# Probability scaling on VectorE, squares on ScalarE, and two reorderings in a two-block transformer kernel

## The chip, the cores and the metric

The kernel runs on one core of a Trainium2 chip. The metric is the device time of one execution in microseconds, median of the runs. Everything is fp32; products of TensorE that matter are made from split operands, see below.

## The reference, cut to what matters

Two different transformer blocks follow each other on x of 256 tokens by 1024 features, each with two layers. The first block has, per layer, half a swiglu feed-forward step (ffn1), a mixing step and another half feed-forward step (ffn2), each behind a root-mean-square norm:

```python
def rmsnorm(x, g):
    y = x32 * lax.rsqrt(jnp.mean(x32 * x32, axis=-1, keepdims=True) + EPS)
    return (y * g)
def window_attention(q, k, v, sinks):
    ...
    p = jnp.exp(s - m)
    p = p / (jnp.sum(p, axis=-1, keepdims=True) + jnp.exp(sink - m))
    o = jnp.einsum('bckgqs,bcskd->bcqkgd', p, vb)
```

Mixing adds up three branches: windowed attention with sinks, attention to a memory, and a gated linear recurrence. The second block has dilated attention beside an rwkv7 branch, and a mixture of 32 experts in 4 groups: softmax over the groups, softmax over the 8 experts of the best group, the two best of these.

```python
    grp_prob = jax.nn.softmax(hf @ w_group_router + b_group_router)
    grp_p, grp_idx = lax.top_k(grp_prob, 1)
    top_p, top_i = lax.top_k(jax.nn.softmax(sel_logits), 2)
    gates = grp_p * top_p / jnp.sum(top_p)
```

## The kernel before, in words

**Layout and split.** The residual is kept turned (`c.xT`: 128 partitions, 8 tiles of features, 256 tokens). Weights come as a stream of 1 MB chunks (`SLOT`s) through three raw buffers. For each chunk q ScalarE makes a rounded high part (`high`, L542, 128x2048) and VectorE the low part, raw less high (`low`, L690). TensorE multiplies high by high, high by low and low by high (`k_outer` L330, `down` L342: 48 matmuls of 128x256 a chunk). `high(q + 2)` and `low(q + 2)` are issued in slot q, by hand, in each engine's program; the buffer of chunk q is reused for q + 3. The inputs are split alike: `input_high` (L549, ScalarE, times the norm's gain) and `input_low` (L694, VectorE).

**Norms.** x isn't normed before the product. The product is made with the gained x, and 1/rms is multiplied in afterwards. Meanwhile GpSimd sums the squares: `x_squares` calls `first` and `more` (L2281, L2284, L2285) for four pairs of feature tiles, seven operations of 128x512. Slot 0 of a stage is followed on TensorE by `norm_sums` (L356, waits for `squares_in`) and slot 1 by `norm_spread` (L361); between them VectorE makes the inverse root (`norm_root`) with a root by ScalarE. There are seven such sums: at the start, and at the ends of ffn1, mix and ffn2 of both layers.

**Tails.** At each of these ends VectorE's `tail` adds the finished psum banks to x, pair by pair (L719, `x_ready`), and makes the next low inputs between; ScalarE's `tail` makes the high inputs, only at the ends of mix and ffn2. The end of ffn1 has inputs of its own (the memory first), and GpSimd's `gained` product (L2323) follows its sums.

**Attention in mix.** Five units per layer (`UNITS`; unit_slot(u) = 7 + 2u): scores on TensorE, `prepare` on VectorE (slot + 1), `exps` on ScalarE (slot + 1), `inverse` on VectorE (slot + 2: sink added, reciprocal, L800, L801), then GpSimd multiplies the 128x1024 probabilities by the reciprocals (L2328, `probs_ready`), then TensorE's `turn` (L424, behind the matmuls of slot + 2), copies by VectorE and ScalarE, `outs` in slot + 3. In VectorE's program `inverse` stands ahead of the `low(q + 2)` of its slot.

**Start.** ScalarE and VectorE split the eight inputs, then chunks 0 and 1. ScalarE then makes `t.rate` with an Exp and a Ln.

**Routing (`third_vector`, `third_scalar`, `third_pool`).** Row statistics; logits; the best group (`first_top`); its expert logits, less their maximum (L2041); ScalarE's exponentials of both softmaxes (L1963, L1965) behind two row products `rows_normed` (L1961); VectorE's low part of row tile 1 (L2044, `rows_split`), GpSimd's rows of tile 0 (L2129, L2131). Then the experts' choice and `assigned_ready` (L2057), five small matmuls (L1835 to L1839) that count places, `place1`, `select(0)`, and the gather of the rows for the first pair of experts. Expert weights are streamed by SyncE's queue into 7 and 6 buffers that are refilled as TensorE frees them.

The functions print below; they are quoted here only by name.

Of the kernel before, what the change touches and what calls it, by code (L numbers as in the profile page):

```python
# [7 lines left out]
F32 = mybir.dt.float32  # L8
ALU = mybir.AluOpType
# [168 lines left out]
def first_tensors(nc, c, x_at, xT_at):  # L178
# [29 lines left out]
    t.squares, t.sums, t.diag, t.r_bc, t.r_mem = take("squares", 512), take("square_sums", 512), take("diagonals", TT, P), take("inverse_rms", SEQ), take("memory_rms", SEQ)  # L208
    t.ones = take("all_ones", P)
# [70 lines left out]
def sync_program(nc, sp, c, m, a):  # L280
# [25 lines left out]
    for s in range(SLOTS2):  # L306
# [4 lines left out]
        if s == 6:  # L311
            sp.wait_ge(m["spread_read"], 9)
            for dst, name in ((t.bias, "bias"), (t.masks, "masks"), (t.head_ones, "head_ones"), (t.ident2, "ident2"), (t.lora, "lora"), (t.gup, "gup")):
                sp.dma_start(dst[:], a[name]).then_inc(m["second_here"], 16)

# [215 lines left out]
def scalar_program(nc, act, c, m):  # L531
# [18 lines left out]

    def tail(l, which, gain, dst):
        no = 3 * l + TAILS[which]
        for k in range(KT):
            if k % 2 == 0:
                act.wait_ge(m["x_ready"], 4 * no + k // 2 + 1)
            input_high(c.xT, k, gain, dst)
# [103 lines left out]

    act.wait_ge(m["x_here"], 48)
    for k in range(KT):
        input_high(c.xT, k, gain(0, "ffn1"), t.hsA)
    high(0)
    high(1)
    lam = t.par[:, :, PAR["lam"]]
    do(nc.scalar.activation(t.rate[:], lam, ACT.Exp, scale=-1.0))
    do(nc.scalar.activation(t.rate[:], t.rate[:], ACT.Ln, bias=1.0), m["rate_done"])
    for l in range(DEPTH):
        b0 = l * LAYER_SLOTS  # L670
        ffn(l, "ffn1", b0, t.hsA)
        mix(l, b0 + FFN_SLOTS)
# [7 lines left out]
def vector_program(nc, dve, c, m):  # L680
# [112 lines left out]
    def inverse(l, u):  # L793
# [7 lines left out]
        do(V.reciprocal(total, total), m["inverse_ready"])  # L801

# [113 lines left out]

    dve.wait_ge(m["x_here"], 48)
    for k in range(KT):
        input_low(0, "ffn1", c.xT, k, gain(0, "ffn1"), t.hsA)
    low(0)  # L920
    low(1)
    dve.wait_ge(m["rate_done"], 1)
# [1024 lines left out]
def third_scalar(nc, act, c, m):  # L1947
# [51 lines left out]
def third_vector(nc, dve, c, m, do):  # L1999
# [42 lines left out]
    dve.wait_ge(m["rows_in"], 4)  # L2042
    dve.wait_ge(m["rows_normed"], 2)
    V.scalar_tensor_tensor(t.xn[1][:, 1, :], c.x[:, 1, :], t.stat3[:, 2, 1:2], t.xn[0][:, 1, :].bitcast(F32), ALU.mult, ALU.subtract).then_inc(m["rows_split"], 1)  # L2044
# [15 lines left out]
    do(tt(one[:, 7], one[:, 5], one[:, 6], ALU.add))  # L2060
    do(V.reciprocal(one[:, 7], one[:, 7]))
    do(tt(one[:, 7], one[:, 7], one[:, 3], ALU.mult))
# [13 lines left out]
    do(V.tensor_copy(t.most[:], t.most_f[:]))  # L2076
    do(tt(e8[:, 2], e8[:, 2], e8[:, 1], ALU.mult))
# [192 lines left out]
def pool_program(nc, pool, c, m):  # L2270
# [18 lines left out]
    def x_squares(l, which):  # L2289
        first, more = squares(c.xT)  # L2290
        for b in range(4):
            if which is None:
                pool.wait_ge(m["x_here"], 48)
            else:
                pool.wait_ge(m["x_ready"], 4 * (3 * l + TAILS[which]) + b + 1)
            (more if b else first)(b)
# [22 lines left out]
    x_squares(0, None)  # L2319
    for l in range(DEPTH):  # L2320
        ffn(l, "ffn1")
        x_squares(l, "ffn1")
# [6 lines left out]
        x_squares(l, "mix")  # L2329
# [195 lines left out]
```

## Time and profile before

| | |
|---|---|
| runs | 2180.59, 2177.79, 2180.57 us; median 2180.57 |
| the profiled execution | 2180.74 us, its span 2179.0 us |
| TensorE busy | 2062.2 us (95%), 16420 matmuls |
| VectorE, ScalarE, GpSimd busy | 1123.6, 821.9, 274.5 us |
| granted TensorE clock, mean | 0.979 |
| moved | 470.65 MB |

The busy shares are means over stages of different kinds. The first block lies at about 0 to 1360 us, the second's attention and rwkv part to 1680, the routing to 1711 and the experts behind it. In the profile PE is TensorE, PEld its weight loads, ACT ScalarE, DVE VectorE, POOL GpSimd, SP the queue of transfers; the number in brackets in a timeline row is the idle time before it and who ended it.

### The profile page before, as it was taken

How to read it: one execution, taken by the hardware profiler on the slowest of the kernel's cores; microseconds unless marked ns; L12 is line 12 of the kernel's file. 1: busy time of each engine (PE TensorE's matmuls, PEld its weight loads, DVE VectorE, ACT ScalarE, POOL GpSimd, SP SyncE). 2: the span in 40 equal slices, each digit the busy share in tenths (PEclk: the TensorE clock that was granted, in tenths of full speed). 3: DMA queues.
4: the chain of work that ended last, by engine and by line, in shares of the span. 5: the costliest groups of instructions: out<-in, count | busy, mean ns of one | idle time of the engine just before them, and what ended most of it. 6: DMA issues, size and time to landing. Idle time of an engine off the chain costs nothing.

```text
span 2179.0 us, 36910 instructions
## 1 busy us (share of the span) xinstructions
PE 2062.2 (95%) x16420; PEld 1778.0 (82%) x16420; DVE 1123.6 (52%) x1264; ACT 821.9 (38%) x980; POOL 274.5 (13%) x129
## 2 busy tenths in 40 slices
PE   6999999999999999999999999999988899999997
PEld 6999889999999999889999999998878344444443
DVE  6565565676556555565686555657666211111111
ACT  4444345634334343346644434547023111111111
POOL 3312111002112212212002112011000000000000
PEclk9999999999999999999999999999989799999999
DMA  6555433454554555443454554533028699999994
GB/s 228 182 190 174 174 127 126 169 180 174 178 191 176 192 200 177 156 154 117 155 188 168 187 178 171 218 126 116 3 98 345 250 427 426 424 425 424 426 427 194
DMA packets 61697, 470.65 MB, mean 216 GB/s; under 512 B 11233, under 2 KB 12385, under 8 KB 13281
## 3 DMA queue, kind: packets, MB, share of 16 engines
q1 hardware_dynamic: 61536, 468.27, 56.4%
q8 instruction: 131, 2.15, 0.4%
q14 instruction: 30, 0.24, 0.0%
HBM read 467.20 MB, written 1.05 MB: 215 GB/s over the span
## 4 chain that ended last, share of the span: by engine, by line
PE 78%; DVE 8%; DMA 6%; ACT 4%; POOL 2%; issue 1%; SPq 0%; DVEq 0%; ACTq 0%; POOLq 0%
PE psum L330 40%; PE psum L342 13%; PE psum L1869 8%; DMA down<-in_experts_dram 6%; PE psum L1908 4%; DVE weights_low L690 2%; PE psum L1126 2%; ACT weights_high L542 2%; PE psum L1178 2%; PE psum L1850 1%; POOL probabilities L2328 1%; DVE inputs_a_low L694 1%; PE psum L1889 1%; PE psum L1025 1%; DVE inputs_b_low L694 1%
## 5 line engine op out<-in xcount | busy, mean ns | idle before, releaser
L542 ACT ACTIVATE weights_high<-weights_raw 128x2048 fp32r<-128x2048 f32 x246 | 470.3, 1914 | 717.8 <-PE psum L330 469.1
L690 DVE TENSOR_TENSOR weights_low<-weights_raw,weights_high 128x2048 fp32r<-128x2048 f32 x246 | 573.0, 2332 | 321.4 <-ACT weights_high L542 320.8
L330 PE MATMUL psum<-inputs_a_high,weights_high 128*128 128x256 f32 x1744 | 502.2, 288 | 22.4 <-DVE weights_low L690 20.7
L330 PE MATMUL psum<-inputs_a_low,weights_high 128*128 128x256 f32 x1744 | 494.9, 284 | 0.0
L330 PE MATMUL psum<-inputs_a_high,weights_low 128*128 128x256 f32 x1744 | 494.7, 284 | 0.0
L330 PEld LDWEIGHTS psum<-inputs_a_high,weights_high 128*128 128x128 f32 x1744 | 336.1, 193 | 29.5 <-DVE weights_low L690 21.6
L330 PEld LDWEIGHTS psum<-inputs_a_low,weights_high 128*128 128x128 f32 x1744 | 336.3, 193 | 0.5
L330 PEld LDWEIGHTS psum<-inputs_a_high,weights_low 128*128 128x128 f32 x1744 | 335.9, 193 | 0.0
L330 PE MATMUL psum<-inputs_b_high,weights_high 128*128 128x256 f32 x896 | 257.1, 287 | 2.4 <-DVE inputs_b_low L694 2.2
L330 PE MATMUL psum<-inputs_b_low,weights_high 128*128 128x256 f32 x896 | 255.3, 285 | 0.0
L330 PE MATMUL psum<-inputs_b_high,weights_low 128*128 128x256 f32 x896 | 255.2, 285 | 0.0
L1869 PE MATMUL psum<-gate_up,gathered 128*64 128x512 f32 x1024 | 228.4, 599 | 1.4 <-DVE gathered L2086 1.4
L342 PE MATMUL psum<-hidden_high,weights_high 128*128 128x256 f32 x704 | 198.4, 282 | 1.7 <-DVE hidden_low L750 1.7
L342 PE MATMUL psum<-hidden_low,weights_high 128*128 128x256 f32 x704 | 197.8, 281 | 0.0
L342 PE MATMUL psum<-hidden_high,weights_low 128*128 128x256 f32 x704 | 197.7, 281 | 0.0
L1869 PEld LDWEIGHTS psum<-gate_up,gathered 128*64 128x64 f32 x1024 | 76.3, 138 | 142.3 <-issue 140.5
L2306 POOL TENSOR_TENSOR gate_again<-gate_silu,inverse_rms 128x512 f32<-128x512 f32 x44 | 119.4, 2713 | 572.4 <-ACT gate_silu L574 572.4
L330 PEld LDWEIGHTS psum<-inputs_b_high,weights_high 128*128 128x128 f32 x896 | 173.9, 194 | 4.2 <-DVE inputs_b_low L694 3.4
L330 PEld LDWEIGHTS psum<-inputs_b_low,weights_high 128*128 128x128 f32 x896 | 173.8, 194 | 0.1
L330 PEld LDWEIGHTS psum<-inputs_b_high,weights_low 128*128 128x128 f32 x896 | 173.6, 194 | 0.0
L1908 PE MATMUL psum<-down,expert_hidden_turned 128*64 128x512 f32 x512 | 122.2, 626 | 15.9 <-DMA down<-in_experts_dram 14.3
L342 PEld LDWEIGHTS psum<-hidden_high,weights_high 128*128 128x128 f32 x704 | 132.6, 188 | 2.4 <-issue 2.4
(493 smaller groups left out, 2836.5 us busy)
## 6 DMA issues: line engine op xcount, KB each, us to landing
weights_raw<-in_stream_dram SPq DMA_DIRECT2D x245, 1024.0 KB, 4.8
gate_up<-in_experts_dram SPq DMA_DIRECT2D x64, 2048.0 KB, 26.9
down<-in_experts_dram SPq DMA_DIRECT2D x64, 1024.0 KB, 25.6
rel_bias<-in_bias_dram SPq DMA_DIRECT2D x1, 2304.0 KB, 8.0
memory_turned<-in_memT_dram SPq DMA_DIRECT2D x2, 1024.0 KB, 7.7
residual_turned<-in_xT_dram SPq DMA_DIRECT2D x1, 1024.0 KB, 6.9
out_dram<-output_rows SPq DMA_DIRECT2D x4, 256.0 KB, 2.4
gate_a_blocks<-in_wa_dram SPq DMA_DIRECT2D x4, 128.0 KB, 5.3
```

The lines of the kernel that those rows point to most:

```text
L330: last = nc.tensor.matmul(ps[:, bank, f * SEQ:(f + 1) * SEQ], x, y, start=(k == 0 and n == 0 and f == 0), stop=(k == kt - 1 and n == 2), s ...
L342: last = nc.tensor.matmul(ps[:, 4 + d // 2, d % 2 * SEQ:(d % 2 + 1) * SEQ], x, y, start=(first and n == 0 and f == 0 and d % 2 == 0), stop ...
L542: nc.scalar.activation(t.high[:, q % NBUF, :], t.raw[:, q % NBUF, :], ACT.Copy).then_inc(m["high_done"], 1)
L690: V.tensor_tensor(t.low[:, q % NBUF, :], t.raw[:, q % NBUF, :], t.high[:, q % NBUF, :].bitcast(F32), ALU.subtract).then_inc(m["split_done" ...
L694: V.scalar_tensor_tensor(dst[1][:, k, :], src[:, k, :], gain[:, k:k + 1], dst[0][:, k, :].bitcast(F32), ALU.mult, ALU.subtract).then_inc(m ...
L1025: last = mm(ps[:, bank, h * SEQ:(h + 1) * SEQ], x, y, start=(k == 0 and n == 0 and h == 0), stop=(k == KT - 1 and n == 2), skip_group_chec ...
L1126: last = mm(ps[rows(x), n % 2 * 4 + 2 * h + half, j * w:(j + 1) * w], left(h, half, j, x), rhs, start=True, stop=True)
L1178: last = mm(ps[:, bank0 + d // 2, d % 2 * SEQ:(d % 2 + 1) * SEQ], x, y, start=(first and n == 0 and f == 0 and d % 2 == 0), stop=(final an ...
L1850: last = mm(ps[:, 2 + n, :], t.sel[:, p % 2, h, :], x[:, h, n * 512:(n + 1) * 512], start=(h == 0 and i == 0), stop=(h == 1 and i == 1))
L1869: last = mm(out, t.xgath[:, k, e * SLOTS:(e + 1) * SLOTS], w, start=(k == 0), stop=(k == KT - 1))
L1908: last = mm(ps[e * SLOTS:(e + 1) * SLOTS, 2 + n, :], t.ehidT[:, half * 2 + f, e * SLOTS:(e + 1) * SLOTS], t.dn[g % DOWN_UNITS][:, w:w + 51 ...
L2306: G.tensor_tensor(t.gr[:], t.gated[:], t.r_bc[:].unsqueeze(1).to_broadcast([P, 2, SEQ]), ALU.mult).then_inc(m["gated_again"], 1)
```

## The change

1. Scaling: `inverse` on VectorE multiplies the probabilities straight behind its reciprocal; GpSimd's loop over five units is gone.
2. Squares: ScalarE squares each pair of x in one 128x512 activation (`square`) into four buffers; GpSimd adds three times. ScalarE's `tail` has a square behind each pair's inputs, and a new `tail` without inputs at the end of ffn1. The signal of `t.rate` is counted in the same semaphore.
3. Start: `high(0)` and `low(0)` come ahead of the inputs.
4. Routing: the two exponentials come ahead of the row products, the experts' one first; VectorE's row product goes behind the assignment, and the group's sum and reciprocals behind `select(0)`.

```diff
@@ first_tensors
+    t.squares_more = place("squares_more", [512], t.squares_at + 4096)
+def squared_before(no):
+    return 4 * no + (no > 0)
@@ scalar_program
+    def square(b):
+        dst = (t.sums[:], t.squares[:], t.squares_more[:], t.gs[:].rearrange("p f q -> p (f q)"))[b]
+        nc.scalar.activation(dst, c.xT[:, 2 * b:2 * b + 2, :].rearrange("p f q -> p (f q)"), ACT.Square).then_inc(m["squared"], 1)
     def tail(l, which, gain, dst):
         no = 3 * l + TAILS[which]
-        for k in range(KT):
-            if k % 2 == 0:
-                act.wait_ge(m["x_ready"], 4 * no + k // 2 + 1)
-            input_high(c.xT, k, gain, dst)
+        for b in range(4):
+            act.wait_ge(m["x_ready"], 4 * no + b + 1)
+            if dst is not None:
+                for k in (2 * b, 2 * b + 1):
+                    input_high(c.xT, k, gain, dst)
+            square(b)
...
+    high(0)
     act.wait_ge(m["x_here"], 48)
     for k in range(KT):
         input_high(c.xT, k, gain(0, "ffn1"), t.hsA)
-    high(0)
     high(1)
+    for b in range(4):
+        square(b)
...
         ffn(l, "ffn1", b0, t.hsA)
+        tail(l, "ffn1", None, None)
@@ vector_program
         do(V.reciprocal(total, total), m["inverse_ready"])
+        S = t.S[:, u % 2, :].rearrange("p (h s) -> p h s", h=H)
+        V.tensor_tensor(S, S, total.unsqueeze(2).to_broadcast([P, H, L]), ALU.mult).then_inc(m["probs_ready"], 1)
...
+    low(0)
     dve.wait_ge(m["x_here"], 48)
     for k in range(KT):
         input_low(0, "ffn1", c.xT, k, gain(0, "ffn1"), t.hsA)
-    low(0)
     low(1)
-    dve.wait_ge(m["rate_done"], 1)
+    dve.wait_ge(m["squared"], 5)
@@ third_scalar
+    act.wait_ge(m["logits_shifted"], 2)
+    A(t.e8[:, 1], t.e8[:, 1], ACT.Exp).then_inc(m["logits_exp"], 1)
+    A(t.g4[:, 1], t.g4[:, 1], ACT.Exp).then_inc(m["logits_exp"], 1)
     for h in range(TT):
         A(t.xn[0][:, h, :], c.x[:, h, :], ACT.Identity, scale=t.stat3[:, 2, h:h + 1]).then_inc(m["rows_normed"], 1)
-    act.wait_ge(m["logits_shifted"], 1)
-    A(t.g4[:, 1], t.g4[:, 1], ACT.Exp).then_inc(m["logits_exp"], 1)
-    act.wait_ge(m["logits_shifted"], 2)
-    A(t.e8[:, 1], t.e8[:, 1], ACT.Exp).then_inc(m["logits_exp"], 1)
@@ third_vector
-    dve.wait_ge(m["rows_in"], 4)
-    dve.wait_ge(m["rows_normed"], 2)
-    V.scalar_tensor_tensor(t.xn[1][:, 1, :], ...).then_inc(m["rows_split"], 1)
     dve.wait_ge(m["logits_exp"], 1)
-    do(V.tensor_reduce(one[:, 3], g4[:, 1], AX.X, ALU.add))
-    do(V.reciprocal(one[:, 3], one[:, 3]))
-    dve.wait_ge(m["logits_exp"], 2)
     do(V.tensor_reduce(one[:, 4], e8[:, 1], AX.X, ALU.add))
...
     do(last, m["assigned_ready"])
+    dve.wait_ge(m["rows_in"], 4)
+    dve.wait_ge(m["rows_normed"], 2)
+    V.scalar_tensor_tensor(t.xn[1][:, 1, :], ...).then_inc(m["rows_split"], 1)
...
     select(0)
...
+    dve.wait_ge(m["logits_exp"], 2)
+    do(V.tensor_reduce(one[:, 3], g4[:, 1], AX.X, ALU.add))
+    do(V.reciprocal(one[:, 3], one[:, 3]))
@@ pool_program
+    def x_squares(no):
+        for b, part in enumerate((t.squares[:], t.squares_more[:], t.gs[:].rearrange("p f q -> p (f q)")), 1):
+            pool.wait_ge(m["squared"], squared_before(no) + b + 1)
+            do(G.tensor_tensor(t.sums[:], t.sums[:], part, ALU.add), m["squares_in"] if b == 3 else None)
...
-        for u in range(5):
-            H, L = len(UNITS[u][1]), UNITS[u][2]
-            pool.wait_ge(m["inverse_ready"], 5 * l + u + 1)
-            S = t.S[:, u % 2, :].rearrange("p (h s) -> p h s", h=H)
-            G.tensor_tensor(S, S, t.stats[:, u % 2, 2, 0:H].unsqueeze(2).to_broadcast([P, H, L]), ALU.mult).then_inc(m["probs_ready"], 1)
```

## Rows read from the trace of the kernel before

**Rows 1.** The chain that ended last, from the page: shares of the span by engine.

```profile
PE 78%; DVE 8%; DMA 6%; ACT 4%; POOL 2%; issue 1%; SPq 0%; DVEq 0%; ACTq 0%; POOLq 0%
```

**Rows 2.** By tile: duration ns min/median/max, first and last start us, forms.

```profile
L2328 POOL TENSOR_TENSOR probabilities<-probabilities,soft_stats x10: 1896/3998/4000, 282.3 to 1019.0; 128x1024 f32<-128x1024 f32 x10
...
L2285 POOL TENSOR_TENSOR square_sums<-square_sums,squares x24: 1261/1350/3220, 11.3 to 1362.8; 128x512 f32<-128x512 f32 x24
...
L694 DVE SCALAR_TENSOR_TENSOR inputs_b_low<-memory_turned,params,inputs_b_high x16: 477/478/1521, 111.1 to 819.1; 128x256 fp32r<-128x256 f32 x16
```

**Rows 3.** The start: window (busy PE, PEld, DVE, ACT, POOL, clock, DMA, GB/s), timelines, chain.

```profile
0.00:10.00 10.00, 0.00 (x0) 0.00 (x0) 0.46 (x1) 2.36 (x4) 3.07 (x7) 1.00 0.82 317
...
8.92 3.30 ACT L549 ACTIVATE inputs_a_high<-residual_turned,params 128x256 fp32r<-128x256 f32 x8 [6.89 <-DMA params<-in_par_dram]
12.12 3.69 ACT L542 ACTIVATE weights_high<-weights_raw 128x2048 fp32r<-128x2048 f32 x2
...
9.54 8.90 DVE L694 SCALAR_TENSOR_TENSOR inputs_a_low<-residual_turned,params,inputs_a_high 128x256 fp32r<-128x256 f32 x8 [9.54 <-ACT inputs_a_high L549]
18.36 4.48 DVE L690 TENSOR_TENSOR weights_low<-weights_raw,weights_high 128x2048 fp32r<-128x2048 f32 x2
...
20.70 8.33 PE psum L330 x48
...
29.82 5.86 PE psum L330 x48
...
36.11 5.76 PE psum L330 x48
```

**Rows 4.** Ends of ffn1: VectorE and TensorE timelines, chain in both layers, a window.

```profile
216.29 6.35 DVE L690 TENSOR_TENSOR weights_low<-weights_raw,weights_high 128x2048 fp32r<-128x2048 f32 x2
...
224.94 1.87 PE L356 MATMUL psum<-all_ones,square_sums 128*128 128x2 f32 x8 [3.55 <-POOL square_sums L2285]
...
226.81 7.67 PE psum L330 x48
...
894.56 8.24 PE psum L330 x48
...
225.00:227.00 2.00, 2.00 (x9) 2.00 (x10) 0.16 (x1) 0.00 (x0) 2.00 (x1) 0.50 0.88 373
```

**Rows 5.** Attention, layer 0: TensorE turns with the idle time before; VectorE's broadcast product.

```profile
284.30 1.09 PE L424 MATMUL psum<-identity,probabilities 128*128 128x128 f32 x8 [1.39 <-POOL probabilities L2328]
...
302.38 1.90 PE L424 MATMUL psum<-identity,probabilities 128*128 128x128 f32 x8 [2.53 <-POOL probabilities L2328]
...
336.89 1.09 PE L424 MATMUL psum<-identity,probabilities 128*128 128x128 f32 x8 [1.51 <-POOL probabilities L2328]
...
354.88 1.09 PE L424 MATMUL psum<-identity,probabilities 128*128 128x128 f32 x8 [1.89 <-POOL probabilities L2328]
...
1409.57 3.57 DVE L1485 TENSOR_TENSOR queries_keys<-queries_keys,qk_stats 128x768 f32<-128x768 f32 x4
```

**Rows 6.** End of mix, layer 0: VectorE timeline, chain; ScalarE behind the last ffn2.

```profile
499.24 3.92 DVE L694 SCALAR_TENSOR_TENSOR inputs_b_low<-residual_turned,params,inputs_b_high 128x256 fp32r<-128x256 f32 x4
...
505.42 6.03 PE psum L330 x48
...
1361.84 3.30 ACT L1325 ACTIVATE gained_squares<-residual_turned,params 128x256 f32<-128x256 f32 x8
```

**Rows 7.** Routing: timelines of VectorE, GpSimd and TensorE, and a window.

```profile
1689.40 0.17 DVE L2041 TENSOR_TENSOR routing_e<-routing_e,routing_one 128x16 f32<-128x16 f32 x1
...
1690.36 1.89 POOL L2129 TENSOR_TENSOR residual<-residual,routing_stat 128x1024 f32<-128x1024 f32 x1 [22.28 <-PE psum L1832]
1692.33 2.34 POOL L2131 TENSOR_TENSOR normed_rows_low<-residual,normed_rows_high 128x1024 fp32r<-128x1024 f32 x1
...
1699.51 0.64 PE L1835 MATMUL psum<-routing_assigned,before 128*128 128x32 f32 x2 [6.73 <-DVE routing_assigned L2057]
...
1706.00:1716.00 10.00, 7.44 (x24) 3.10 (x24) 2.05 (x5) 2.37 (x3) 0.00 (x0) 0.52 0.00 0
```

More of the change, by code:

```diff
@@ L663, in scalar_program @@
         input_high(c.xT, k, gain(0, "ffn1"), t.hsA)
-    high(0)
     high(1)
+    for b in range(4):
+        square(b)
     lam = t.par[:, :, PAR["lam"]]
     do(nc.scalar.activation(t.rate[:], lam, ACT.Exp, scale=-1.0))
-    do(nc.scalar.activation(t.rate[:], t.rate[:], ACT.Ln, bias=1.0), m["rate_done"])
+    do(nc.scalar.activation(t.rate[:], t.rate[:], ACT.Ln, bias=1.0), m["squared"])
     for l in range(DEPTH):
@@ L2041, in third_vector @@
     do(tt(e8[:, 1], e8[:, 0], spread(one[:, 2], N_PER), ALU.subtract), m["logits_shifted"])
-    dve.wait_ge(m["rows_in"], 4)
-    dve.wait_ge(m["rows_normed"], 2)
-    V.scalar_tensor_tensor(t.xn[1][:, 1, :], c.x[:, 1, :], t.stat3[:, 2, 1:2], t.xn[0][:, 1, :].bitcast(F32), ALU.mult, ALU.subtract).then_inc(m["rows_split"], 1)
     dve.wait_ge(m["logits_exp"], 1)
-    do(V.tensor_reduce(one[:, 3], g4[:, 1], AX.X, ALU.add))
-    do(V.reciprocal(one[:, 3], one[:, 3]))
-    dve.wait_ge(m["logits_exp"], 2)
     do(V.tensor_reduce(one[:, 4], e8[:, 1], AX.X, ALU.add))
@@ L2059, in third_vector @@
     do(last, m["assigned_ready"])
-    do(tt(one[:, 7], one[:, 5], one[:, 6], ALU.add))
-    do(V.reciprocal(one[:, 7], one[:, 7]))
-    do(tt(one[:, 7], one[:, 7], one[:, 3], ALU.mult))
+    dve.wait_ge(m["rows_in"], 4)
+    dve.wait_ge(m["rows_normed"], 2)
+    V.scalar_tensor_tensor(t.xn[1][:, 1, :], c.x[:, 1, :], t.stat3[:, 2, 1:2], t.xn[0][:, 1, :].bitcast(F32), ALU.mult, ALU.subtract).then_inc(m["rows_split"], 1)
     dve.wait_ge(m["places_ready"], 1)
@@ L2076, in third_vector @@
     do(V.tensor_copy(t.most[:], t.most_f[:]))
+    dve.wait_ge(m["logits_exp"], 2)
+    do(V.tensor_reduce(one[:, 3], g4[:, 1], AX.X, ALU.add))
+    do(V.reciprocal(one[:, 3], one[:, 3]))
+    do(tt(one[:, 7], one[:, 5], one[:, 6], ALU.add))
+    do(V.reciprocal(one[:, 7], one[:, 7]))
+    do(tt(one[:, 7], one[:, 7], one[:, 3], ALU.mult))
     do(tt(e8[:, 2], e8[:, 2], e8[:, 1], ALU.mult))
@@ L2287, in squares @@
         return first, more
[L2289 to L2296, printed above, removed]
+    def x_squares(no):
+        for b, part in enumerate((t.squares[:], t.squares_more[:], t.gs[:].rearrange("p f q -> p (f q)")), 1):
+            pool.wait_ge(m["squared"], squared_before(no) + b + 1)
+            do(G.tensor_tensor(t.sums[:], t.sums[:], part, ALU.add), m["squares_in"] if b == 3 else None)
     def ffn(l, which):
@@ L2318, in pool_program @@
     G.memset(t.wx[:], 0.0).then_inc(m["zeroed"], 1)
-    x_squares(0, None)
+    x_squares(0)
     for l in range(DEPTH):
         ffn(l, "ffn1")
-        x_squares(l, "ffn1")
+        x_squares(3 * l + 1)
         G.tensor_tensor(t.xg[:], c.xT[:], t.par[:, l, PAR["mix"]].unsqueeze(2).to_broadcast([P, KT, SEQ]), ALU.mult).then_inc(m["gain_done"], 1)
-        for u in range(5):
-            H, L = len(UNITS[u][1]), UNITS[u][2]
-            pool.wait_ge(m["inverse_ready"], 5 * l + u + 1)
-            S = t.S[:, u % 2, :].rearrange("p (h s) -> p h s", h=H)
-            G.tensor_tensor(S, S, t.stats[:, u % 2, 2, 0:H].unsqueeze(2).to_broadcast([P, H, L]), ALU.mult).then_inc(m["probs_ready"], 1)
-        x_squares(l, "mix")
+        x_squares(3 * l + 2)
         ffn(l, "ffn2")
-        x_squares(l, "ffn2")
+        x_squares(3 * l + 3)
     second_pool(nc, pool, c, m)
@@ L2340 @@
               "lru_gates_read", "decay_done", "room_done", "room_root", "scanned", "lru_out", "lru_high", "lru_split", "merged", "merged_high", "merged_split",
-              "rate_done", "x_turned", "prepared", "second_here", "natural_read", "turned_read", "chunk_squared", "qk_scaled", "qk_turned",
+              "squared", "x_turned", "prepared", "second_here", "natural_read", "turned_read", "chunk_squared", "qk_scaled", "qk_turned",
               "q_taken", "k_taken", "gate2_done", "x_gained", "part_mixed", "mixed", "squashed", "loras_ready", "sigmoids", "gates_copied", "kk_sums",
```

## The prediction, made before the change was run

> **What bounds the kernel now.** I read the page first, then the chain of waits in order of time, then TensorE's idle times with their releasers, and at each of those the timelines of ScalarE, VectorE and GpSimd side by side. The profiled execution took 2180.74 us for a span of 2179.0, so 1.74 us lie around the span; the median of the three runs is 2180.57, 0.2 us less. The chain [rows 1] is 78% TensorE, so the first block is matmul after matmul. What the change can touch are the seams: places where TensorE waits for a norm's sums, for turned probabilities or for its input parts. There are five kinds: the start, the two ends of ffn1, the ten attention units, the four ends of "mix" and ffn2, and the routing before the experts.
>
> **One behaviour sets most prices.** GpSimd and VectorE hold each other up. GpSimd's 128x1024 scaling takes 1.90 us at the least and 4.00 at the median, its 128x512 addition 1.26 at the least and 3.22 at the most, and VectorE's 128x256 low part of an input 0.48 us where GpSimd is quiet and 1.52 at the most [rows 2]. So an instruction of one that starts while the other is busy waits to its end. The change takes work from GpSimd (ten scalings; four of seven operations of each of the seven sums of x squared), which pays twice.
>
> **Start.** Now ScalarE makes the eight high inputs at 8.92 to 12.2, and only then the two high weights (3.69 us for two); VectorE needs 8.90 us for the eight low inputs, since GpSimd squares beside it, and splits the first weights last, so TensorE starts at 20.70 [rows 3]. The change splits chunk 0 first. Its transfer is the first in the queue. The first 10 us move 317 GB/s on average, 3.2 MB, and inputs of 1.2 MB together with chunk 0 are there at 8.92, so I estimate chunk 0 for 6 us: high 6.0 to 8.0, low (2.24 us) to 10.3, the first low input at 10.7, TensorE starts at 10.75. Its slot took 8.33 us and, I assume, takes that again: 19.1. Now the squares: ScalarE comes to them behind high(1), at 14.1, and ends at 16.2; GpSimd's first addition meets low(1) (14.1 to 16.3) and then three by 1.3 give 20.2. So the next slot starts at 21.1 in place of 29.82. **-8.7 us**. Bounds: -6.9 if chunk 0 lands with the inputs at 8.9, -9.9 if the additions are in time.
>
> **Ends of ffn1 (two).** GpSimd's seven operations meet VectorE's two low weights (6.35 us for two that alone take 4.48), and TensorE stands 3.55 us before the sums, then runs on at half clock: the row of 225 to 227 has a granted clock of 0.50, which is the 1.2 GHz level, after that idle time. The sums take 1.87 us where at full clock they take 0.8, the slot behind them 7.67, in the other layer 8.24, in place of 5.76 [rows 4]. With the squares on ScalarE (0.6 us each, beside TensorE's last matmuls) two of the three additions are over before the first low weight begins at 216.9; the third waits for it until 219.1 and ends at 220.4, before the slot ends at 221.4. The stall and the clock loss go: 3.4 + 1.1 + 1.9 = 6.4, and 6.8 in the other layer. **-13.2 us**. Bound: if VectorE takes both low weights first, the sums come 1.1 late, -11. ScalarE now stands 1.2 us longer before the high weights of mix slot 2, which are needed 11 us later. GpSimd's gain product (3.60 us) is behind it and may block the norm's small products; 0.9 us are left. If that cover goes, it costs up to 1 us each.
>
> **Attention (five units a layer).** TensorE's turn waits for GpSimd in units 0, 1, 3, 4: 1.39, 2.53, 1.51, 1.89 us, unit 2 is hidden [rows 5]. VectorE's product with a broadcast column is 3.57 us for four of 128x768, so 1.18 us for 128x1024, straight behind the reciprocal; GpSimd needs 4.0, so the probabilities come 2.8 us earlier [rows 2, 5]. That covers all four waits except in unit 0, where GpSimd was fast (1.90): 0.8 of 1.39. Sum 6.7 a layer. After the 2.53 wait the turn took 1.90 us in place of 1.09; with that and its successors 1.0 more. **-15.4 us** for both layers. The price is 1.18 us in VectorE ten times, ahead of the low weights. That split is for the slot after next; a whole slot (5.8 us) hides it. Behind it stand also the turned copy, which TensorE reads only a slot later, and the preparation of the next unit's scores, which comes sooner because the turn does. Bounds: -10, if the serial chain ScalarE weights, exponentials, reciprocal decides unit 1, and -17.
>
> **Ends of mix and of ffn2 (four).** VectorE makes the last four low inputs in 3.92 us, alone 1.9, then the low weights, and TensorE gets its next slot only at 505.42 [rows 2, 6]. The tail loses 3.9 us in all to GpSimd's 8.4 (seven operations). 3.9 us of additions remain, so 54% would go, 2.1 us; but the additions now come later, where VectorE's row is densest, so I take about 1.25. **-5 us**, bounds -3 and -9 (slot 0's own matmuls limit it to some 2.2 each). ScalarE's square sits between the input pairs, 0.9 + 0.6 us against a matmul pace of 1.4; it delays nothing unless a table must be loaded. Eight squares run straight behind the input copies in 3.30 us [rows 6], with the Silu table in place and no load. The Trainium skill (ScalarE: Activation LUTs, Table sets) names relu, copy, identity and abs as the functions found in every set, and Square is not among these; read strictly, a load of about 1.28 us could stand before the squares of a tail, and seven of them would take 9 us from the gain. The rows decide, and I take none.
>
> **Routing.** The exponential of the expert logits can run at 1689.6, right after its subtraction, instead of behind the two row products, and VectorE's row product moves behind the assignment. From there 17 small operations by 0.2 us lead to the assignment: 1693.2 instead of 1699.5, 6.3 earlier [rows 7]. But GpSimd now works just then: 1.89 and 2.34 us of products that start at 1691.1. About 4.0 of these block VectorE's small products: assignment at 1697.2. **-2.3 us**; bound -5.7. The Trainium skill (SBUF, State Buffer, Who interferes with whom) says that VectorE instructions with two SBUF inputs are blocked for the whole GpSimd instruction, while tensor_reduce is not; by that the small products wait, which gives the same 2.3. No row here shows small ones beside GpSimd. The experts' stream is a transfer bound later, but in 1706 to 1716 no transfer runs, and the stream resumes with the first buffer that TensorE frees, so the gain passes through.
>
> **Sum.** 8.7 + 13.2 + 15.4 + 5.0 + 2.3 = 44.6 us: 2180.7 - 44.6 = 2136.1; I say 2136.
>
> **Rivals.**
> Attention gives half: the chain over ScalarE decides, and the early scaling only turns the wait around. For it: unit 0 and 1 are linked over ScalarE and VectorE. Against: the releaser of all eight waits is GpSimd. 2144, chance 0.13.
> Routing is not blocked: VectorE's small products slip past GpSimd, 5.7 in place of 2.3, and the half clock ends sooner (2 us): 2131, chance 0.12.
> The squares come late: a table load, or additions behind low weights at both ffn1 ends, so the stall stays partly and the clock falls again. 6 to 12 us less: 2145, chance 0.10.
> Nothing: what is won in the first block is given back later. A measurement of this kernel can't tell under 0.2% (4.4 us) from no change. Against: the streams are idle at the seams. Chance 0.02.
> Slower: the scaling ahead of VectorE's low weights is not hidden. Then each unit costs 1.2 us and, with TensorE idle, a slow-clock slot as after the sums (2.5 us): 10 x 3.7 = 37 us, no gain of its own, against 29.2 from the other parts: 2180.7 - 29.2 + 37 = 2188.5. It decides only if the low split ends later than TensorE's end of the following slot, so if VectorE were over 5 us behind. Chance 0.02.
> The forecast itself has 0.61.
>
> **Range.** Low: 2136 less 1.2 (start), 1.6 (attention), 4 (tails), 3.4 (routing), that is 2126. High: 1.8 at the start, 2.2 at ffn1, 5.4 in attention, 2 at the tails, 11 in all, 2147; it takes in the first and third rival too. Faster by over 0.2%: 0.96; within: 0.02; slower: 0.02.
>
> **What would show it.** The first matmul near 11 us and no GpSimd square in the trace; no wait over 0.5 us of the sums on GpSimd at the ends of ffn1 and a granted clock of 1.0 there; the turn's four waits gone, VectorE's scaling near 1.2 us; VectorE's low inputs still stretched, the weights behind the tails 1 us earlier; the assignment 2 to 6 us earlier against the last matmul of the second block. A first matmul after 15 us, a table load before a square, or turns that wait for VectorE would prove me wrong.

## The result and the profile after

The median of three runs is 2153.01 us (2146.62, 2153.01, 2154.31), against 2180.57 before: a ratio of 0.987, 95% interval [0.985, 0.989]. The change makes the kernel 1.3% faster, but it gives 27.6 us where 44.6 were forecast, and the median lies 6.0 us above the upper end of the range. The profiled execution took 2146.62 us (span 2144.7, 34.3 less than before).

The sum is checked seam by seam, by the starts of TensorE's slots in the chain of waits. After the change, with the start (us) and the length of each piece:

```profile
21.33 7.35 PE psum L337 x48
29.11 5.76 PE psum L337 x48
...
215.18 5.86 PE psum L337 x48
221.04 0.43 PE psum L368 x2
...
359.75 25.31 PE psum L337 x211
...
477.86 5.95 POOL square_sums L2309
483.85 1.86 PE psum L363 x8
485.71 7.62 PE psum L337 x48
...
675.32 5.95 POOL square_sums L2309
...
683.18 7.85 PE psum L337 x48
...
1142.70 6.01 PE psum L337 x48
```

The five kinds of seams, layer 0 first (the same slot boundary of both chains is compared, profiled execution against profiled execution):

| stretch | before | after | change | forecast |
|---|---|---|---|---|
| start to slot 2 | 36.11 | 29.11 | -7.0 | -8.7 |
| ffn1 to its end, layers 0 and 1 | 198.80, 197.91 | 192.36, 191.05 | -13.3 | -13.2 |
| attention, layers 0 and 1 | 146.99, 146.89 | 138.28, 138.31 | -17.3 | -15.4 |
| end of mix, layer 0 | 38.24 | 42.29 | **+4.05** | -1.25 |
| end of ffn2, layer 0 | 26.59 | 30.84 | **+4.25** | -1.25 |
| end of mix, layer 1 | 38.23 | 36.59 | -1.64 | -1.25 |
| last ffn2 with its end | 190.47 | 189.58 | -0.89 | -1.25 |
| second block up to the routing, the experts | | | +0.4 | 0 |
| routing, to the gather | 24.17 | 21.27 | -2.9 | -2.3 |

The differences add up to the 34.3 us of the spans within rounding. One kind has the wrong sign in sum, the ends of mix and ffn2: two of the four are over 4 us longer than before. This is VectorE, GpSimd and TensorE at the end of mix, layer 0, from the timeline of the changed kernel (start, us, engine, line, operation, count, and in brackets the idle time before):

```profile
475.44 1.36 POOL L2309 TENSOR_TENSOR square_sums<-square_sums,squares_more 128x512 f32<-128x512 f32 x1
...
476.17 2.10 DVE L710 SCALAR_TENSOR_TENSOR inputs_b_low<-residual_turned,params,inputs_b_high 128x256 fp32r<-128x256 f32 x4
...
477.86 5.94 POOL L2309 TENSOR_TENSOR square_sums<-square_sums,gate_scaled 128x512 f32<-128x512 f32 x1 [1.05 <-ACT gate_scaled L560]
...
478.19 4.48 DVE L706 TENSOR_TENSOR weights_low<-weights_raw,weights_high 128x2048 fp32r<-128x2048 f32 x2
...
483.85 1.86 PE L363 MATMUL psum<-all_ones,square_sums 128*128 128x2 f32 x8 [3.57 <-POOL square_sums L2309]
```

and the same place in layer 1 of the same execution:

```profile
1137.24 2.10 DVE L710 SCALAR_TENSOR_TENSOR inputs_b_low<-residual_turned,params,inputs_b_high 128x256 fp32r<-128x256 f32 x4
...
1138.92 1.57 POOL L2309 TENSOR_TENSOR square_sums<-square_sums,gate_scaled 128x512 f32<-128x512 f32 x1 [1.05 <-ACT gate_scaled L560]
1139.26 5.58 DVE L706 TENSOR_TENSOR weights_low<-weights_raw,weights_high 128x2048 fp32r<-128x2048 f32 x2
1141.19 0.95 PE L363 MATMUL psum<-all_ones,square_sums 128*128 128x2 f32 x8
1142.70 0.39 PE L337 MATMUL psum<-inputs_b_high,weights_high 128*128 128x256 f32 x1 [0.56 <-DVE weights_low L706]
```

The engines' rows stand in the same distance to each other: GpSimd begins the third addition while VectorE is in the last of its low inputs, 0.33 us ahead of the first row of low weights. In layer 1 GpSimd goes next and is done in 1.57 us, and VectorE's two low weights take 5.58 us. In layer 0 VectorE goes next, with both low weights (4.48 us, what two take alone), and the addition ends 5.94 us after it began. Below this is called a race: it is won where the addition goes ahead of the low weights, and lost where it is held behind them. Behind the lost one TensorE has nothing to do for 3.57 us, and runs on at the lower of its two clocks (0.50, that is 1.2 GHz). Windows of the changed kernel behind the two seams, columns as in [rows 3]; behind the short wait of layer 1 the clock is at its upper level:

```profile
484.00:487.00 3.00, 3.00 (x14) 3.00 (x15) 0.81 (x5) 1.05 (x2) 0.00 (x0) 0.50 0.97 377
...
1143.00:1148.00 5.00, 5.00 (x44) 5.00 (x43) 4.15 (x10) 2.01 (x2) 0.00 (x0) 1.00 0.84 320
```

Price of a lost race: the idle time of 3.57 us, 0.35 more from the sums to the slot (1.86 against 1.51, which holds the 0.56 of waiting for the low weights), 1.6 to 1.8 in the slot (7.62 and 7.85 against 6.01). That is 5.5 to 5.8 us. Measured by the whole stretch, lost against won, it is 5.4 to 6.2 us at seven lost ends in the profiles of the changed kernel, e0, e5 and e6, and 4.6 at one. It is the very stall that the change takes away from the ends of ffn1 [rows 4], at another seam. The profiled execution lost two of three races of this kind. At the fourth end, that of the last ffn2, only one low weight is ready; there the addition took 1.57 us, and a loss is cheaper (see e0).

At the other seams the rows are as forecast or nearly so. The two ends of ffn1, of which one is shown: two additions are over or under way as the low weights begin, the third gets its turn behind the first of them, and TensorE doesn't wait.

```profile
208.75 1.30 POOL L2309 TENSOR_TENSOR square_sums<-square_sums,squares_more 128x512 f32<-128x512 f32 x1 [0.18 <-ACT squares_more L560]
209.29 6.21 DVE L706 TENSOR_TENSOR weights_low<-weights_raw,weights_high 128x2048 fp32r<-128x2048 f32 x2
...
210.18 3.17 POOL L2309 TENSOR_TENSOR square_sums<-square_sums,gate_scaled 128x512 f32<-128x512 f32 x1
214.23 0.95 PE L363 MATMUL psum<-all_ones,square_sums 128*128 128x2 f32 x8
```

The scaling and the first turn, which answer to [rows 5]; the three other waits of the turn are gone:

```profile
268.83 1.23 DVE L819 TENSOR_TENSOR probabilities<-probabilities,soft_stats 128x1024 f32<-128x1024 f32 x1
270.11 1.09 PE L431 MATMUL psum<-identity,probabilities 128*128 128x128 f32 x8 [0.66 <-DVE probabilities L819]
```

### The profile page after: what moved, and what is told of

The parts are those of the page before. It is cut to its first block, busy times and chain, and to the rows that moved or that the text cites. A ratio compares the mean times of both kernels' runs of the same rounds, so it can differ in the third digit from the quotient of the medians.

```text
span 2144.7 us, 36893 instructions
## 1 busy us (share of the span) xinstructions
PE 2057.8 (96%) x16420; PEld 1777.9 (83%) x16420; DVE 1122.7 (52%) x1274; ACT 836.1 (39%) x1008; POOL 219.5 (10%) x91
## 4 chain that ended last, share of the span: by engine, by line
PE 84%; DMA 6%; DVE 5%; ACT 3%; issue 1%; POOL 1%; SPq 0%; ACTq 0%; DVEq 0%; POOLq 0%
PE psum L337 43%; PE psum L349 13%; PE psum L1887 8%; DMA down<-in_experts_dram 6%; PE psum L1926 4%; PE psum L1043 3%; PE psum L1144 2%; PE psum L1196 2%; DVE weights_low L706 1%; PE psum L1868 1%; PE psum L1907 1%; ACT weights_high L549 1%; PE psum L450 1%; POOL square_sums L2309 1%; PE psum L1875 1%
```

## The experiments

Theory L (lost race): the loss at the ends of mix and ffn2 is GpSimd's third addition, which is sometimes held behind both low weights. Rival S: it is ScalarE's squares, which stand between the input pairs and before the high weights. e0, e2, e3 and e9 ran on one chip, e1, e4, e5 and e6 on a second, e10 to e13 on a third, each set beside the kernel before, whose medians there were 2180.26, 2180.04 and 2180.17 us. All ratios are to it.

### The changed kernel again, and the race decided both ways

**e0, the changed kernel, five runs more.** No edit.

> The changed kernel as it is, as a control. Theory L (lock race): at the ends of mix and ffn2 GpSimd's third addition and VectorE's two low weights of 128x2048 want the same port; where the addition comes second it takes 5.9 us in place of 1.6, TensorE stands 3.6 us and loses its clock, about 5.7 us for each such end. Which ends lose varies from execution to execution, so runs scatter between 2135 (none lost) and 2154 (three lost), in steps of about 6. Rival S (ScalarE late): the squares themselves come late, and the scatter has another cause; then the runs lie together.

Measured: 2136.96, 2139.07, 2139.21, 2147.71, 2149.90; median 2139.21, ratio 0.983 [0.981, 0.985]. Same program, and 13.8 us below the first median. Of the three costly races the profiled run (2139.07) lost one, at the end of mix in layer 0, and won two. At the last ffn2, the fourth end, its addition was held behind the one low weight, and TensorE waited 1.39 us:

```profile
477.73 5.93 POOL L2309 TENSOR_TENSOR square_sums<-square_sums,gate_scaled 128x512 f32<-128x512 f32 x1 [1.06 <-ACT gate_scaled L560]
478.06 4.48 DVE L706 TENSOR_TENSOR weights_low<-weights_raw,weights_high 128x2048 fp32r<-128x2048 f32 x2
483.72 1.87 PE L363 MATMUL psum<-all_ones,square_sums 128*128 128x2 f32 x8 [3.58 <-POOL square_sums L2309]
...
674.94 1.58 POOL L2309 TENSOR_TENSOR square_sums<-square_sums,gate_scaled 128x512 f32<-128x512 f32 x1 [1.05 <-ACT gate_scaled L560]
675.28 5.58 DVE L706 TENSOR_TENSOR weights_low<-weights_raw,weights_high 128x2048 fp32r<-128x2048 f32 x2
...
1324.39 3.75 POOL L2309 TENSOR_TENSOR square_sums<-square_sums,gate_scaled 128x512 f32<-128x512 f32 x1 [1.05 <-ACT gate_scaled L560]
...
1328.19 1.05 PE L1248 MATMUL psum<-all_ones,square_sums 128*128 128x2 f32 x8 [1.39 <-POOL square_sums L2309]
```

So the end of ffn2 in layer 0, lost in the first profile, is won here, and the last one, won there, is lost. The outcome changes from one execution to the next. A loss at the last end makes the stretch behind it 1.6 us longer here, and 3.2 in e6.

The two profiles differ in one more place, and there the additions aren't the cause, since e9 and e12, in which none can be lost, differ there as well. In the second block, the time from the start of 736 small matmuls to that of the last 192 products ahead of the routing is 103.9 us in the first profile and 100.6 here. The first 10 us of it, the first profile above, with the granted clock third from the end:

```profile
1520.00:1530.00 10.00, 9.96 (x272) 9.76 (x274) 5.85 (x9) 0.00 (x0) 0.00 (x0) 0.83 0.02 3
...
1515.00:1525.00 10.00, 9.73 (x313) 9.46 (x314) 6.86 (x11) 0.00 (x0) 0.00 (x0) 1.00 0.01 3
```

It is over 102 us in the profiles of before, e3, e4, e5, e9, e11 and e13, and under 101 in those of e2, e6 and e12. So a difference of some 3 us between two executions need not be a race.

**e2, every race won.** VectorE waits for the third addition before its low weights.

```diff
+        dve.wait_ge(m["squares_in"], 3 * l + 2 + 2)
         low(b0 + FFN_SLOTS + MIX_SLOTS + 1)
...
+        dve.wait_ge(m["squares_in"], 3 * l + 3 + 2)
         low(b0 + LAYER_SLOTS + 1)
```

> VectorE waits for squares_in before the two low weights at the four ends of mix and ffn2, so the third addition always comes first. Theory L: no end is lost, the first low weight starts 1 us later than where the race is won: 2137 to 2141 with a scatter under 2 us. Rival S: the wait only adds 1 us or more to each end, 2150 to 2160.

Measured: 2134.97 (2132.76 to 2136.20), ratio 0.979 [0.978, 0.980]. This is 2 us below what was expected: to hold the low weights costs 0.2 us an end (36.77 us against 36.59 where the race is won by itself), not 1. TensorE waits 0.74 us for the low weights in place of 3.57 for the addition, and its slot stays at 6.01:

```profile
477.81 1.57 POOL square_sums L2311
479.41 2.30 DVE weights_low L706
481.75 6.01 PE psum L337 x48
```

**e3, the three costly races lost.** GpSimd's third addition waits for both low weights at three ends.

```diff
+            if b == 3 and no in (2, 3, 5):
+                pool.wait_ge(m["split_done"], {2: FFN_SLOTS + MIX_SLOTS, 3: LAYER_SLOTS, 5: LAYER_SLOTS + FFN_SLOTS + MIX_SLOTS}[no] + 3)
```

> GpSimd's third addition waits until both low weights are made, at the end of mix and ffn2 of layer 0 and of mix of layer 1: all three races are lost on purpose. Theory L: 2150 to 2155 without scatter, near the slow runs of the changed kernel; each of these ends 4 us longer than in the kernel before. Rival S: no more than 1 us each, since the addition is not what counts.

Measured: 2154.52 (2153.19 to 2155.59), ratio 0.988 [0.986, 0.989]. The chain has the long slots at all three places:

```profile
487.39 7.57 PE psum L337 x48
685.12 7.68 PE psum L337 x48
1148.84 7.88 PE psum L337 x48
```

The two upper runs of the first three (2153.01, 2154.31) lie where e3 is, the lowest of all eight (2136.96) next to e2. Three losses cost (2154.5 - 2135.0) / 3 = 6.5 us each by the medians. By the three stretches of both profiled executions they cost 5.8, 5.9 and 6.1 us, 17.8 in all. Of that 0.3 each belong to this experiment: TensorE waits 3.88 us in place of 3.57, since the addition starts only behind the weights, where in a race it was already waiting. Both ends of the spread are made on purpose by the order of two instructions alone. That shows theory L. ScalarE's work is the same in e2 and e3, so S can't be the cause of the 20 us between them.

### Additions away from GpSimd

**e9, the third addition on VectorE at the four ends, all three at the start.** The two others stay on GpSimd, so that no GpSimd instruction is open when VectorE reaches its low weights.

```diff
@@ vector_program
+    def adds(no, parts=(1, 2, 3)):
+        for b, part in enumerate((t.squares[:], t.squares_more[:], t.gs[:].rearrange("p f q -> p (f q)")), 1):
+            if b in parts:
...
+                ins = V.tensor_tensor(t.sums[:], t.sums[:], part, ALU.add)
...
+    adds(0)
     dve.wait_ge(m["squared"], 5)
...
+        adds(3 * l + 2, (3,))
         low(b0 + FFN_SLOTS + MIX_SLOTS + 1)
```

> The third addition at the four ends, and all three at the start, made by VectorE ahead of the low weights (0.7 us each): GpSimd has nothing left that can meet them. Theory L: 2132 to 2136, without scatter: four ends at 29.6 us from the last down chunks to the next slot in place of 34.2 or 30.2, and the start 2 to 3 us shorter as the wait before the first sums (1.8 us) and the slow clock behind it (1.6 us) go. Rival S: the ends gain nothing, 2145 or more.

Measured: 2129.59 (2127.60 to 2134.14), ratio 0.977 [0.975, 0.978]. On VectorE the addition takes 0.68 us, TensorE has no idle time over 0.3 us at these ends, and the sums no longer lie on the chain:

```profile
475.13 0.60 DVE square_sums L753
475.73 2.21 DVE weights_low L709
477.99 6.02 PE psum L340 x48
484.44 5.76 PE psum L340 x48
```

The end of mix takes 36.11 us (448.33 to 484.44), 2.1 less than before and 0.7 less than in e2. The median is 2.4 us below the expected range. Of the 5.4 us between e2 and e9, 3.1 come from the start: without the late sums slot 2 begins at 25.96 us in place of 29.05.

**e1, all additions of all seven sums on VectorE.**

```diff
+        adds(3 * l + 1)
         low(b0 + FFN_SLOTS + 1)
...
+        adds(3 * l + 2)
...
+        adds(3 * l + 3)
@@ pool_program
-    x_squares(0)
...
+        pool.wait_ge(m["squares_in"], 3 * l + 3)
```

> All three additions of all seven sums on VectorE, none on GpSimd. Lock race: no race anywhere, so no scatter; but three additions (2.0 us) stand ahead of the low weights at each of the four ends of mix and ffn2 in place of one, so 1 us more per end than with the third alone there: 2131 to 2135. At the ends of ffn1 nothing changes, since both ways are in time. Rival (GpSimd's first two additions cost VectorE as much as they save): equal to the kernel with only the third moved, 2130.

Measured: 2130.83 (2127.13 to 2133.55), ratio 0.978 [0.976, 0.979]: the same as e9 within the spread of either, as the rival said. The end of mix takes 36.11 us in both, so to move the other two additions as well costs nothing there. At the end of ffn1 there is a loss of another kind. GpSimd, without additions, is earlier with its gain product, and the second low weight of VectorE takes 5.70 us beside it, so the norm's small products come late and TensorE waits 1.48 us for `diagonals`:

```profile
208.08 5.58 POOL L2351 TENSOR_TENSOR gained<-residual_turned,params 128x2048 f32<-128x2048 f32 x1 [14.49 <-DVE square_sums L750]
...
210.12 5.70 DVE L706 TENSOR_TENSOR weights_low<-weights_raw,weights_high 128x2048 fp32r<-128x2048 f32 x1
```

The prediction had named that product as a danger. In the changed kernel it held one small product of the norm for 1.54 us (at 217.45), which the slot hid; it costs time only with the additions moved away.

### One part undone at a time, races left in

**e4, without the squares part** (GpSimd makes all seven operations as before, the other parts stay).

```diff
-    def square(b):
...
-            square(b)
@@ pool_program
-    def x_squares(no):
+    def x_squares(l, which):
+        first, more = squares(c.xT)
+        for b in range(4):
...
+            (more if b else first)(b)
```

> The change without its squares: GpSimd squares and adds as before; scaling, start and routing as changed. By the parts read from the traces the squares bring 13.3 us at the two ends of ffn1 and take between 0 and 5.7 us at each of three other ends; the start without them has seven operations of GpSimd against VectorE's eight low inputs, so it keeps less. I expect 2150 to 2156. Rival: if the squares were the whole gain, 2170 or more.

Measured: 2152.83 (2151.34 to 2153.71), ratio 0.988 [0.986, 0.989]. Against e2, which ran on another chip, the squares are worth 17.9 us (forecast 13.2 + 5 = 18.2), against e0 13.6, and against the first three runs of the changed kernel nothing (2153.01). So where three races are lost, the squares part gives back all that it wins. The stall at the ends of ffn1 is there again:

```profile
216.88 1.05 PE L356 MATMUL psum<-all_ones,square_sums 128*128 128x2 f32 x8 [3.57 <-POOL square_sums L2286]
```

**e5, the scaling back on GpSimd.** The loop over five units stands in `pool_program` again, the product is out of `inverse`.

```diff
@@ vector_program
-        V.tensor_tensor(S, S, total.unsqueeze(2).to_broadcast([P, H, L]), ALU.mult).then_inc(m["probs_ready"], 1)
```

> The change without the scaling on VectorE: GpSimd scales the ten units. The scaling brought 17.3 us of attention by the milestones in the traces: 2154 to 2158 against runs of the changed kernel of 2137 to 2140 (or more by 5.7 for each lost race). Rival (half of the gain was ScalarE's chain and comes anyway): 2146.

Measured: 2165.42 (2164.80 to 2166.34), ratio 0.993 [0.992, 0.995]. A miss, 7 us above what was expected, and 26.2 us above e0. Its profile has lost the race at both ends of mix (waits of 3.57 and 3.58 us for the sums) and won that of ffn2. Two losses of 5.5 to 5.8 us on e2's 2135.0 plus the 17.3 us of the attention stretches give 2163.5, 2 us short. That this explains the miss was only a reading until e10.

**e6, the inputs first.** `high(0)` and `low(0)` go behind the inputs again.

```diff
-    high(0)
     act.wait_ge(m["x_here"], 48)
...
+    high(0)
     high(1)
```

> The change with the eight inputs split ahead of chunk 0, as before. With the squares on ScalarE VectorE's inputs are not held up any more, so part of the start's gain stays: TensorE starts when inputs (12.9) and low(0) (16.0) are made, at 16 in place of 10.4, but before, the first sums made it wait 1.8 us and lose its clock; the sums now come while slot 0 runs. So only 3 to 5 us are lost: 2141 to 2145 plus races. Rival (the order is the whole 7 us): 2146.

Measured: 2140.58, 2142.28, 2152.78, 2156.36; median 2147.53, ratio 0.984 [0.981, 0.987]. It spreads over 16 us. The profiled run (2156.36) lost all three races, and the cheaper one at the last ffn2. The median of such a kernel says how the races fell, so the part's own price can't be read here.

### The same with the races gone

These take e9 (2129.59) as their base, where no race is left. The runs of the four spread over 2.8 to 5.2 us, those of e9 over 6.5.

**e10, e9 with the scaling on GpSimd** (the edit of e5).

> Base: the version with the third addition on VectorE (2129.6 us), where no race between GpSimd's additions and VectorE's low weights is left at the ends of mix and ffn2. Undone on top of it: the scaling of the probabilities goes back to GpSimd. Theory A (the attention part is worth what the two attention stretches differ by, 8.7 and 8.6 us): 2129.6 + 17.3 = 2147, range 2145 to 2149, and 17 us longer attention stretches. Rival B (the scaling on GpSimd costs more than that, about 26 us, as 2165.4 against 2139.2 suggested, and the outcome of the races has nothing to do with that): 2155 or more.

Measured: 2146.21 (2144.75 to 2149.98), ratio 0.984 [0.983, 0.986]. The scaling is worth 16.6 us. Theory A holds, and e5's further 10 us (over e0, which had lost one in its profile) are mostly its two lost ones: 2135.0 of e2, 16.6 for the scaling and 11.3 for two losses are 2162.9, and 2.5 us stay unexplained. The waits of [rows 5] are all back, to 0.01 us (1.38, 2.52, 1.51 and 1.89 in layer 0); three of them:

```profile
267.42 1.09 PE L434 MATMUL psum<-identity,probabilities 128*128 128x128 f32 x8 [1.38 <-POOL probabilities L2362]
...
285.50 1.97 PE L434 MATMUL psum<-identity,probabilities 128*128 128x128 f32 x8 [2.52 <-POOL probabilities L2362]
...
338.04 1.09 PE L434 MATMUL psum<-identity,probabilities 128*128 128x128 f32 x8 [1.89 <-POOL probabilities L2362]
```

**e11, e9 with the inputs first** (the edit of e6).

> Same base (2129.6 us). Undone: the first chunk of weights is split behind the eight inputs again, the squares and the additions at the start stay as in the base. Theory A (TensorE's first matmul sets everything behind it at the start): first matmul near 16.3 in place of 10.4, of which up to 1 us is made up in the wait for the second slot: 2134 to 2136. Rival B (the start is bound by the squares and high(1), so the order is worth little): under 2131.5.

Measured: 2134.91 (2134.30 to 2137.06), ratio 0.980 [0.978, 0.981]. The first matmul comes at 16.27 in place of 10.41, 5.9 later. At slot 2 4.9 us of it are left (30.82 against 25.96), and the medians differ by 5.3: the order of the start is worth some 5 us.

**e12, e9 with the routing of before.** The exponentials go behind the row products, VectorE's row product and the group's sum and reciprocal ahead of the choice.

```diff
@@ third_scalar
-    act.wait_ge(m["logits_shifted"], 2)
-    A(t.e8[:, 1], t.e8[:, 1], ACT.Exp).then_inc(m["logits_exp"], 1)
-    A(t.g4[:, 1], t.g4[:, 1], ACT.Exp).then_inc(m["logits_exp"], 1)
     for h in range(TT):
...
```

> Same base (2129.6 us). Undone: the routing's exponentials and row products in the order of before. Theory A (2.8 to 2.9 us by the stretch from the second block's last matmuls to the assignment, and the experts' stream passes it on): 2132.5, range 2131.5 to 2133.5, the stretch at 20.9 us. Rival B (the experts' stream takes it back): 2129.6 within 1 us though the stretch is longer.

Measured: 2133.39 (2130.85 to 2134.32), ratio 0.979 [0.977, 0.980]. The difference to e9 is 3.8 us by the medians, 2.8 by the stretch from the rows' matmuls to the assignment (13.0 us against 10.2); the runs of both (spread 3.5 and 6.5 us) overlap, so its size is taken from the stretch.

**e13, GpSimd's two row products left to VectorE**, one instruction behind the assignment. This is the fastest version.

```diff
@@ third_vector
+    V.scalar_tensor_tensor(t.xn[1][:, 0, :], c.x[:, 0, :], t.stat3[:, 2, 0:1], t.xn[0][:, 0, :].bitcast(F32), ALU.mult, ALU.subtract).then_inc(m["rows_split_pool"], 1)
     V.scalar_tensor_tensor(t.xn[1][:, 1, :], ...).then_inc(m["rows_split"], 1)
@@ third_pool
-    G.tensor_tensor(c.x[:, 0, :], c.x[:, 0, :], xn, ALU.mult).then_inc(m["row_scaled"], 1)
-    G.tensor_tensor(t.xn[1][:, 0, :], c.x[:, 0, :], t.xn[0][:, 0, :].bitcast(F32), ALU.subtract).then_inc(m["rows_split_pool"], 1)
```

> Same base (2129.6 us), new: GpSimd's two row products of the routing (1.9 and 2.4 us) are left out, and VectorE makes the same low rows in one instruction (1.3 us) behind the assignment. Theory A (GpSimd blocks VectorE's small products for 1.5 and 1.8 us): no small product over 0.4 us, the assignment 3.3 us earlier, of which up to 1.3 us may be lost again before the gather: 2126 to 2128. Rival B (the two long small products are long for another reason): they stay at 1.7 and 2.0 us and the time is 2129.6 to 2131.

Measured: 2125.57 (2122.93 to 2127.43), ratio 0.975 [0.974, 0.976]. In the changed kernel two products of 128x16 that otherwise take 0.17 us took 1.66 and 2.00 us beside GpSimd's rows:

```profile
1659.71 1.89 POOL L2146 TENSOR_TENSOR residual<-residual,routing_stat 128x1024 f32<-128x1024 f32 x1 [23.01 <-ACT normed_rows_high L1982]
...
1659.97 1.66 DVE L2034 TENSOR_TENSOR routing_e<-routing_e,routing_one 128x16 f32<-128x16 f32 x1
...
1661.68 2.37 POOL L2148 TENSOR_TENSOR normed_rows_low<-residual,normed_rows_high 128x1024 fp32r<-128x1024 f32 x1
...
1662.08 2.00 DVE L2031 TENSOR_TENSOR routing_e<-routing_e,routing_one 128x16 f32<-128x16 f32 x1
```

In e13 no product of this kind takes over 0.18 us; the one that took 2.00:

```profile
1642.55 0.17 DVE L2049 TENSOR_TENSOR routing_e<-routing_e,routing_one 128x16 f32<-128x16 f32 x1
```

From the rows' matmuls to the assignment it is 6.9 us in place of 10.2, 3.3 less, as theory A had it, and all of it arrives at the gather.

## Why the prediction was wrong, step by step

**Start: the mechanism right, 1.7 us too much.** Chunk 0 was there at 5.66, TensorE started at 10.43 (said: 10.75), its next slot at 21.33 (said: 21.1). But the sums came 1.80 us after TensorE had run dry, and the slot behind them took 7.35 us at half clock (granted clock 0.50 from 22 to 24), not 5.86. The prediction gave the slot no price for a stall that it had itself computed. The squares on ScalarE don't help here: in e4 the same slot ended at 21.59 + 6.01 = 27.60, and after the change at 28.68. In e9, where VectorE adds and the sums are in time, that slot begins at 19.67 and takes 5.86.

**Ends of ffn1: right.** 13.3 for 13.2, by the rows named beforehand, the third addition between the two low weights included. The half clock behind the stall, read from [rows 4], was rightly counted.

**Attention: right, 1.9 too small.** The waits of layer 0 fell from 7.3 to 0.7 us; the forecast left 0.6. The term that was too small is the half clock behind unit 1's wait: it stretched not only the turn (1.90 for 1.09) but the group of eight matmuls behind it too (1.89 against 1.07). The experiment without races (e10) gave 16.6. VectorE's 1.23 us ahead of its low weights cost nothing, so the slower rival has no support.

**Ends of mix and of ffn2: this is the step that failed.** It said -5 us with bounds of -3 and -9; the profiled execution has +5.8 (4.05 + 4.25 - 1.64 - 0.89), with two of three races lost, and with the third lost too it would be about +11. The step counted how much GpSimd work is left to stretch VectorE's inputs (3.9 of 8.4 us), and it wrote that the additions now come later, "where VectorE's row is densest". It then asked only what that costs VectorE, not what it costs GpSimd's last addition, on which TensorE's sums wait. Before the change, GpSimd's longest addition was 3.22 us [rows 2]; that is the wait for one VectorE instruction, and the bound went no further than that. The question had been asked for the ends of ffn1 ("if VectorE takes both low weights first"), priced at 1.1 us each, and the case of additions behind low weights stood among the rivals, for both ends of ffn1. It didn't stand at mix and ffn2, where VectorE goes from the last input to the weights with no gap, and where TensorE's slot 0 ends early against the addition. Where the races are won the step holds: -1.6 us at the end of mix in the changed kernel, so -5.8 for four ends with the last one's 0.9.

**Squares on ScalarE without a table load: right.** On ScalarE's row of the changed kernel no load stands before a square, neither at the end of ffn1 (0.63 us each) nor at that of mix (0.61 us each).

**Routing: right, 0.6 too small** (2.9 for 2.3). e13 shows what the bound of -5.7 had assumed: without GpSimd's rows another 3.3 us are there. The rule cited in the prediction (the Trainium skill, SBUF — State Buffer, Who interferes with whom), that a VectorE instruction with two inputs in SBUF is blocked for the whole GpSimd instruction, and tensor_reduce is not, is borne out by these rows: the two products end 0.03 us after GpSimd's do (1661.63 against 1661.60, 1664.08 against 1664.05), and a tensor_reduce of 128x16 begun at 1659.77, beside GpSimd's first, took 0.17 us.

**The range.** It was worked out around the terms, and each term's loss was bounded by rows of the kernel before, in which no addition was ever held for two instructions. With the races won by a wait the kernel is at 2133 to 2136, where the forecast was (e2: median 2134.97). That it fits so closely is in part luck, since the start (1.7 too much) and attention (1.9 too little) cancel. With one lost, and the cheap one, it is at 2139 (e0's profiled run), with two at the range's edge (the first profiled run, 2146.62), with three at 2154.5 (e3). The rival at 2145 came nearest by its mechanism, at the wrong ends.

**What stays open.** Why VectorE wins one time and GpSimd the next wasn't found. The rows of a won and of a lost race agree to 0.01 us up to the decision. e5 lost two in its profile and its runs agree within 1.5 us, so the outcome may keep to a pattern in one kernel; nothing here tells on what it depends. Nor was it found why the granted clock falls in some executions outside the seams: in the stretch of the second block shown at e0, and among the experts, where 16 matmuls took 6.38 us at a granted clock of 0.57 in e9's profile and 3.65 at 1.00 in e2's. A difference of about 3 us between two executions can be that, which is why the small parts (start, routing) are sized by their stretches.

## What to carry to other kernels

When GpSimd's and VectorE's work is moved, ask at each place where the two overlap who is first, and price both orders, the one in which the short instruction that others wait for is held behind two long ones included. If both orders are possible, fix the order by a wait or move the short instruction: here that was worth 4 us by the medians of e0 and e2, 18 against the first three runs, and it took the spread of the runs from 13 to 3.4 us. And two medians of one program that differ by 14 us are themselves a finding: a part tried on top of an open race (e5, e6) gives a price with the race's mixed in.

## What the runs showed of the hardware

- An addition of GpSimd that met VectorE's row of instructions was held for 5.94 us, over the end of one low input and two low weights. So the engine that waits isn't sure to be next when an instruction of the other ends: at 478.19 GpSimd had been waiting for 0.33 us and VectorE's next instruction still went first, while at 1139.26 GpSimd did. The Trainium skill (SBUF — State Buffer, Who interferes with whom) says that whoever issues first gets the shared pair of ports for the whole instruction. The rows agree for a single instruction, and differ for a row of them: GpSimd issued 0.33 us ahead of both low weights and was served behind them.
- The hold works in both directions. With the additions gone (e1), one low weight of 2.29 us took 5.70 beside GpSimd's gain product.
- A stall of TensorE of 3.57 us costs 5.5 to 5.8 us in all in the changed kernel: the granted clock behind it is 0.50, and the next slot takes 7.62 and 7.85 us in place of 6.01. Over the lost races in the profiles of e0, e5 and e6 too, that slot takes 7.34 to 8.21 us behind the same stall.
